# Products of constants in TensorE's waits, and four ahead of the turn of every attention head

## The chip, the core and the metric

The kernel runs on one core of a Trainium2 chip. A core has a matrix engine (TensorE; PE in the profile, PEld for its weight loads), a vector engine (DVE), a scalar engine (ACT), GpSimd (POOL) and SyncE (SP), which here issues the DMAs. TensorE reads from SBUF and writes to PSUM, which has 8 banks of 128 partitions x 512 float32. The metric is the device time of one execution in microseconds.

## The reference

One sequence of 256 latent tokens and 256 context tokens, width 1024, float32 throughout, goes through two transformer blocks, three mixers in all:

```
block 1:  h = modulate(rms_norm(x));  gated-delta mixer, both directions, 8 heads;  x += gate * y
          h = modulate(rms_norm(x));  gated MLP with a 3-tap convolution;           x += gate * y
          rms_norm
block 2:  layer 0: pooling mixer + windowed attention (8 query heads of 64, 2 key heads), then SwiGLU
          layer 1: spatial gating mixer (layer norm inside), then a mixture of 8 experts, top 2
          each half: x = layer_norm(ALPHA * x + (1 + g) * y)
attention, per head: s = q k^T / 8 + alibi + mask;  m = max(s, sink)
          p = exp(s - m) / (sum exp(s - m) + exp(sink - m));  out = p v
```

## The kernel before

The program is a chain of blocks (`nc.Block`), each with one instruction list per engine written by hand; every engine arrives at a block's end before any goes on. In a block the engines wait for each other by counting semaphores. Activations lie transposed in SBUF, features on the partitions and tokens along the rows. Weights come through SyncE in 2 MB tiles into a ring of five slots, and TensorE gives a slot back when it has read it.

**Normalisation** (`class Norm`, L368 and on) stands at the head of six blocks besides the first and the last. ACT squares the eight slices of the input (L421), TensorE multiplies a matrix of ones by the squares into PSUM bank 7 (L410; for a layer norm it first does the same with the input into bank 6, L406), DVE adds epsilon (L452), ACT takes the root (L425), DVE inverts it (L454) and multiplies slice by slice (L456), ACT applies scale and shift slice by slice (L434). The block's first products need slice k of that output, so TensorE's next instruction after L410 waits for L434.

**Blocks named below.** `gdn_project` opens with 32 products of 32 columns (L573). `gdn_heads` opens with `decays(0)` (L801, L802), which waits for two products of GpSimd (L1011). `ffn` multiplies the up halves (L1315) and the down tiles (L1328) and ends with eight updates by DVE. The normalisation of the next block starts behind that end. `Route.on_tensor` takes the router's products (L1809), turns the tokens (L1815), counts (L1822), and the experts' tokens are then gathered by L2156; the experts' weights are loaded from when the order of experts is known.

**Attention** (`attention`, L1626 and on). Four steps per head: `scores(h)` (L1645, TensorE), the maximum (L1688 to L1691, DVE) and the exponentials (L1715, L1717, ACT), `invert(h)` (L1696 to L1699, DVE: a diagonal matrix of the inverse sums), `turn(h)` (L1655, TensorE: transposes and scales), a copy (L1723, ACT), and `weigh(h)` (L1665, TensorE). On TensorE the order is turn(h), scores(h + 2), weigh(h - 1); on DVE it is front(h + 1), invert(h). turn(h) waits for invert(h), which stands behind front(h + 1), which waits for scores(h + 1), which stands behind turn(h - 1). Banks 0 to 5 are used.

In the profile a float32 product is two records (a transpose one), so "x8" are four products.

Of the kernel before, what the change touches and what calls it, by code (L numbers as in the profile page):

```python
# [215 lines left out]
class Core:  # L216
# [21 lines left out]
    def take(self, *shape):  # L238
# [9 lines left out]
            a = a.rearrange("p (a b c d) -> p a b c d", a=shape[0], b=shape[1], c=shape[2])  # L248
        return a

    def const(self, name):
        return self.consts[:, CCOLS[name]]

# [113 lines left out]
class Norm:  # L367
# [2 lines left out]

    def __init__(self, core, src, y, stat, eps, centred, out, affine, prepare=None, x=None, x_affine=None, after=None):
        self.after = after
        self.core, self.src, self.y, self.stat, self.eps, self.centred = core, src, y, stat, eps, centred
        self.out, self.affine, self.prepare, self.x, self.x_affine = out, affine, prepare, x, x_affine
        self.n = src.shape[2]
        self.warm = core.take(1)
        (self.squares_ready, self.sums_ready, self.mean_ready, self.centred_ready, self.var_ready, self.root_ready, self.y_ready, self.prepared,
         self.out_ready, self.x_ready, self.warmed, self.chain, self.prepare_chain) = (core.counted("norm_" + s) for s in (  # L380
             "squares", "sums", "mean", "centred", "var", "root", "y", "prepared", "out", "x", "warmed", "chain", "prepare_chain"))
        self.x_due = self.x_ready.at(KT)
# [19 lines left out]
    def sums_on_tensor(self, pe):  # L402
        core, nc, n = self.core, self.core.nc, self.n
        if self.centred:
            for k in range(KT):
                mm = nc.tensor.matmul(core.ps[:, 6, 0:n], core.const("ones"), self.src[:, k], start=(k == 0), stop=(k == KT - 1))  # L406
            mm.then_inc(self.mean_ready.up(1), 1)
        for k in range(KT):
            pe.wait_ge(*self.squares_ready.at(k + 1))
            mm = nc.tensor.matmul(core.ps[:, 7, 0:n], core.const("ones"), self.y[:, k], start=(k == 0), stop=(k == KT - 1))  # L410
        mm.then_inc(self.sums_ready.up(1), 1)

    def squares_on_scalar(self, act):
        nc = self.core.nc
# [122 lines left out]
def gdn_project(core, norm, late_landed, late, h, q, k, v, gate, raw, scalars):  # L537
# [22 lines left out]
    with nc.Block(no_gpsimd_drain=True) as block:  # L560
# [5 lines left out]
        @block.tensor  # L566
        def _(pe):
            mm = nc.tensor.matmul
            for c in range(CHUNKS):
                for kk in range(KT):  # L570
                    if c == 0:
                        pe.wait_ge(*norm.ready(kk))
                    last = mm(core.ps[:, 4, c * 32:(c + 1) * 32], h[:, kk, c * P:(c + 1) * P], w_ba[:, kk], start=(kk == 0), stop=(kk == KT - 1))  # L573
# [148 lines left out]
def gdn_heads(core, window, spare, b_mod, mod, q, k, v, gate, f_sc):  # L722
# [64 lines left out]
    with nc.Block(no_gpsimd_drain=True) as block:  # L787
# [5 lines left out]
        def _(pe):  # L793
# [87 lines left out]
            def beside(h, i):  # L881
# [8 lines left out]
                if h < HEADS:  # L890
# [6 lines left out]
                    if i == 0:  # L897
                        condition()

            decays(0)  # L900
            products(0)
            pe.wait_ge(*S["rt_clear"].at(1))
# [374 lines left out]
def ffn(core, name, norm, rhs, plan, act_buf, finish, side, conv=None, loads=()):  # L1277
# [12 lines left out]
    with nc.Block(no_gpsimd_drain=True) as block:  # L1290
# [13 lines left out]
        def _(pe):  # L1304
# [46 lines left out]
            down(tiles - 1)  # L1351
            pe.wait_ge(*S["act_used"].at(tiles))
            w.tell(pe.nop())

        @block.scalar
        def _(act):
# [53 lines left out]
def first_block(core, x, hall, mod, cond, window, cond2, ada_b, mods, early, middle, late, later):  # L1410
# [9 lines left out]
    def prepare1(done):  # L1420
# [13 lines left out]
    assert core.at <= mark_h  # L1434
    core.at = mark_work
    norm1 = Norm(core, hall, sq, stat, EPS, False, h, lambda k: [
        (slice(0, TC), g1[:, k, 1:2], mod1[:, k, 1:2]), (slice(TC, TALL), g1[:, k, 0:1], mod1[:, k, 0:1])], prepare1)
    late_landed = core.sem("late_landed")
    opening(core, early, middle, late, late_landed, cond, window, cond2, core.col("b_mod")[:, 0:16], mod1, buf, norm1)
    gdn_project(core, norm1, late_landed, len(late), h, q, k, v, gate, raw, scalars)  # L1440
# [185 lines left out]
def attention(core, qt, kt, vrow, dist, mix):  # L1626
# [11 lines left out]
    with nc.Block(no_gpsimd_drain=True) as block:  # L1638
        @block.tensor
        def _(pe):  # L1640
# [27 lines left out]

            scores(0)
            scores(1)  # L1670
            for h in range(Q_HEADS):
                turn(h)
                if h + 2 < Q_HEADS:
                    scores(h + 2)
# [107 lines left out]
class Route:  # L1782
# [18 lines left out]
    def on_tensor(self, pe):  # L1801
# [20 lines left out]
                mm = nc.tensor.matmul(core.ps[:, 1, at * EXPERTS:(at + 1) * EXPERTS], m, self.rank[:, s], start=(n == 0), stop=(n == len(parts) - 1))  # L1822
        mm.then_inc(self.counted.up(1), 1)
        pe.wait_ge(*self.copied.at(4))

    def on_vector(self, dve):
        core, nc = self.core, self.core.nc
# [501 lines left out]
def second_block(core, x, mods, consts2, out, early_at, cond2, ada_b):  # L2329
# [50 lines left out]
            core.cols[:, first:first + 14 * P], set_slots, spare, residual(core, x, mods[1], 40, moe_in))  # L2380
    core.at = mark
    g, b = core.col("ln_g", 4, KT), core.col("ln_b", 4, KT)
    store(core, x, Norm(core, x, sq, stat, LN_EPS, True, x, lambda k: [(slice(0, T), g[:, 3, k:k + 1], b[:, 3, k:k + 1])]), out)
    core.at = base


# [107 lines left out]
```

## Time and profile before

| | |
|---|---|
| median of 3 runs | 2269.96 us (2267.83 to 2269.97) |
| the profiled execution's own time | 2270.03 us |
| its span, first to last instruction | 2268.0 us |
| TensorE busy | 2056.9 us, 91% |
| DVE, ACT, GpSimd busy | 617.2, 340.4, 217.3 us |
| mean granted TensorE clock | 0.947 |
| HBM traffic | 549 MB, 242 GB/s over the span |

The granted clock is what the chip lets TensorE have, as a share of 2.4 GHz. In the windows of this trace it is 1.00 or 0.50 (1.2 GHz), or a mean of these where it changes inside the window. It is listed for idle stretches too. What counts for the time is how much of TensorE's work that others wait for falls into stretches at 0.50.

### The profile page before, as it was taken

Reading aid. Unit: us, or ns where it says so; the run is one execution under the profiler, and the core shown is the slowest. Engines: PE = TensorE matmul, PEld = TensorE weight load, DVE = VectorE, ACT = ScalarE, POOL = GpSimd, SP = SyncE. Lnnn points to the kernel's source line nnn. Section 1 sums busy time; section 2 is a strip of 40 time slices with the busy share of each in tenths; the row PEclk is TensorE's granted clock in tenths of the full one; section 3 lists DMA queues with packets and bytes.
Section 4 is the critical chain, followed back from the end, with each engine's and each line's share of the span. In section 5 each row is a group of like instructions: output and inputs, shape, how many; then the busy total and the mean of one; then the engine's idle time right before and its main releaser. Section 6 shows DMA issues by size and latency. Waiting matters only on the chain. (4 is left out here: it accounts for less than half of the span.)

```text
span 2268.0 us, 28309 instructions
## 1 busy us (share of the span) xinstructions
PE 2056.9 (91%) x12146; PEld 1292.4 (57%) x12146; DVE 617.2 (27%) x1265; ACT 340.4 (15%) x743; POOL 217.3 (10%) x228
## 2 busy tenths in 40 slices
PE   5999799989999888899989879998999899989886
PEld 3745577777888665788878653333333333333433
DVE  1554266653444312333320330010000000000102
ACT  3312233321000122100011220000000000000001
POOL 0110777710000010100001010000000000000000
PEclk8999999999999996999999979999999999999998
DMA  9222222216665430457551039999899989998893
GB/s 405 80 74 75 75 81 77 81 64 239 245 278 218 195 112 1 181 234 290 223 204 38 0 164 393 400 424 428 348 401 423 428 343 401 422 429 369 334 386 151
DMA packets 40907, 550.82 MB, mean 243 GB/s; under 512 B 4560, under 2 KB 6736, under 8 KB 6992
## 3 DMA queue, kind: packets, MB, share of 16 engines
q1 hardware_dynamic: 40784, 549.02, 59.1%
q8 instruction: 96, 1.57, 0.3%
q14 instruction: 27, 0.22, 0.0%
HBM read 547.96 MB, written 1.05 MB: 242 GB/s over the span
## 5 line engine op out<-in xcount | busy, mean ns | idle before, releaser
L1315 PE MATMUL ps<-arena,ring 128*128 128x256 f32 x1408 | 321.3, 386 | 15.0 <-ACT arena L434 8.1
L1315 PEld LDWEIGHTS ps<-arena,ring 128*128 128x128 f32 x1408 | 272.1, 194 | 58.3 <-issue 8.8
L2098 PE MATMUL ps<-ring,arena 128*64 128x512 f32 (+1 forms) x608 | 243.7, 557 | 0.0
L2097 PE MATMUL ps<-ring,arena 128*64 128x512 f32 (+1 forms) x544 | 215.4, 552 | 21.1 <-DMA ring<-weights 20.4
L2097 PE MATMUL ps<-arena 128*64 128x512 f32 (+1 forms) x480 | 189.2, 550 | 10.9 <-DMA arena<-weights 8.2
L590 PE MATMUL ps<-arena,ring 128*128 128x256 f32 (+1 forms) x512 | 172.4, 494 | 0.0
L2298 DVE TENSOR_TENSOR arena<-ps,arena 128x512 f32<-128x512 f32 (+1 forms) x32 | 20.0, 626 | 551.3 <-PE ps L2098 551.3
L2098 PE MATMUL ps<-arena 128*64 128x512 f32 (+1 forms) x416 | 161.8, 544 | 0.0
L1328 PE MATMUL ps<-arena,ring 128*128 128x256 f32 x704 | 159.4, 379 | 0.0
L2097 PEld LDWEIGHTS ps<-ring,arena 128*64 128x64 f32 x544 | 74.3, 140 | 143.4 <-issue 133.2
L495 PE MATMUL ps<-arena,ring 128*128 128x256 f32 x640 | 144.4, 388 | 8.8 <-ACT arena L434 4.1
L2131 PE MATMUL ps<-ring,arena 128*64 128x512 f32 (+1 forms) x688 | 139.6, 604 | 8.4 <-DMA ring<-weights 5.6
L1328 PEld LDWEIGHTS ps<-arena,ring 128*128 128x128 f32 x704 | 132.9, 189 | 20.2 <-issue 1.7
L2131 PE MATMUL ps<-arena 128*64 128x512 f32 (+1 forms) x656 | 132.5, 605 | 12.8 <-issue 6.9
L495 PEld LDWEIGHTS ps<-arena,ring 128*128 128x128 f32 x640 | 124.0, 194 | 29.0 <-issue 10.2
L2097 PEld LDWEIGHTS ps<-arena 128*64 128x64 f32 x480 | 65.1, 138 | 120.9 <-issue 113.0
L590 PEld LDWEIGHTS ps<-arena,ring 128*128 128x128 f32 x512 | 97.6, 193 | 63.7 <-issue 56.4
L1238 DVE SCALAR_TENSOR_TENSOR arena<-arena 128x512 f32<-128x512 f32 x168 | 126.1, 751 | 4.8
L464 POOL TENSOR_SCALAR arena<-arena 128x256 f32<-128x256 f32 x32 | 22.8, 726 | 828.9 <-DVE arena L456 828.9
L2131 PEld LDWEIGHTS ps<-ring,arena 128*64 128x64 f32 (+1 forms) x688 | 42.9, 130 | 98.7 <-issue 97.8
L2106 PE MATMUL ps<-ring,arena 128*32 128x512 f32 (+1 forms) x640 | 95.7, 530 | 0.0
L2131 PEld LDWEIGHTS ps<-arena 128*64 128x64 f32 (+1 forms) x656 | 40.9, 130 | 88.4 <-issue 88.3
(322 smaller groups left out, 2263.5 us busy)
## 6 DMA issues: line engine op xcount, KB each, us to landing
ring<-weights SPq DMA_DIRECT2D x154, 2048.0 KB, 13.7
arena<-weights SPq DMA_DIRECT2D x100, 2048.0 KB, 17.4
ring<-weights SPq DMA_DIRECT2D x6, 1024.0 KB, 5.0
arena<-tokens SPq DMA_DIRECT2D x1, 2048.0 KB, 19.1
arena<-consts SPq DMA_DIRECT2D x1, 1572.0 KB, 14.3
ring<-weights SPq DMA_DIRECT2D x1, 1536.0 KB, 6.6
arena<-params SPq DMA_DIRECT2D x1, 1410.0 KB, 10.9
arena<-tokens SPq DMA_DIRECT2D x1, 1024.0 KB, 32.0
```

What stands on the lines that cost most here:

```text
L464: self.core.nc.gpsimd.tensor_scalar(self.x[:, k], self.y[:, k], scale, shift, ALU.mult, ALU.add).then_inc(self.x_ready.up(1), 1)
L495: mm = nc.tensor.matmul(core.ps[:, f % banks, 0:n], tile[:, k, f * P - c:f * P - c + P], rhs[:, k], start=(k == 0), stop=(k == KT - 1))
L590: last = mm(core.ps[:, f % 4, first:TALL], tile[:, kk, (f % 4) * P:(f % 4 + 1) * P], h[:, kk, first:TALL], start=(kk == 0), stop=(kk == KT ...
L1238: ins = self.core.nc.vector.scalar_tensor_tensor(acc, tile, c, acc, ALU.mult, ALU.add)
L1315: mm = nc.tensor.matmul(core.ps[:, f % banks, half * T:(half + 1) * T], tile[:, k, j * P:(j + 1) * P], rhs[:, k], start=(k == 0), stop=(k ...
L1328: mm = nc.tensor.matmul(acc(m), tile[:, j, m * P:(m + 1) * P], act_buf[:, f % 2], start=(f == 0 and m % 2 == 0), stop=(f == tiles - 1), sk ...
L2097: first = mm(bank[0:64, 0:t.cols], tokens[:, k], wa[:, k], start=(k == 0), stop=(k == KT - 1))
L2098: last = mm(bank[64:128, 0:t.cols], tokens[:, k], wb[:, k], start=(k == 0), stop=(k == KT - 1))
L2106: ins = [mm(G[32 * j:32 * j + 32, 0:t.cols], tokens[:, k], four[j][:, k], start=(k == 0), stop=(k == KT - 1)) for j in range(4)]
L2131: last = mm(out[strip * t.width:(strip + 1) * t.width], a, rows[ab][:, j, half * 512:(half + 1) * 512], start=begins, stop=ends)
L2298: nc.vector.tensor_tensor(act[:, 0:t.cols], U[:, 0:t.cols], silu[:, 0:t.cols], ALU.mult).then_inc(S["act_ready"], 1)
```

## The change

A helper issues n products of two constants (`ones` and `incl0`, both 128 x 128) into a bank that nothing reads at that moment. Each overwrites the same 128 columns. None of them waits for anything or signals anything; they stand in TensorE's list, so what is behind them starts after them.

```
+    def keep_busy(self, n, bank=4):
+        for _ in range(n):
+            self.nc.tensor.matmul(self.ps[:, bank, 0:P], self.const("ones"), self.const("incl0"), start=True, stop=True)
...
 class Norm:
-    def __init__(self, core, src, y, stat, eps, centred, out, affine, prepare=None, x=None, x_affine=None, after=None):
-        self.after = after
+    def __init__(self, core, src, y, stat, eps, centred, out, affine, prepare=None, x=None, x_affine=None, pause=13, after=None):
+        self.after, self.pause = after, pause
...  sums_on_tensor
         mm.then_inc(self.sums_ready.up(1), 1)
+        core.keep_busy(self.pause)
...  gdn_project, ahead of L573
+            core.keep_busy(10, 7)
...  gdn_heads
+            core.keep_busy(9, 0)
             decays(0)
...  ffn, its end
             w.tell(pe.nop())
+            core.keep_busy(12, 0)
...  first_block: norm1 = Norm(..., prepare1, pause=0)
...  attention
             scores(0)
             scores(1)
+            core.keep_busy(15, 6)
             for h in range(Q_HEADS):
+                core.keep_busy(4, 6)
                 turn(h)
...  Route.on_tensor, its end
         pe.wait_ge(*self.copied.at(4))
+        core.keep_busy(16, 2)
...  second_block: the last Norm(..., pause=0)
```

It adds 10 + 9 + 2 x 12 + 6 x 13 + 15 + 8 x 4 + 16 = 184 products to TensorE's list and changes nothing on the other engines.

TensorE's list in the attention block before, from scores(0) and scores(1) (L1645) to the turn of head 3 (L1655); L1665 is `weigh`:

```order
L1645 MATMUL ps<-arena 128x256 x4
L1655 MATMUL ps<-arena 128x128 x4
L1645 MATMUL ps<-arena 128x256 x2
L1655 MATMUL ps<-arena 128x128 x4
L1645 MATMUL ps<-arena 128x256 x2
L1665 MATMUL ps<-arena 64x256 x2
L1655 MATMUL ps<-arena 128x128 x4
L1645 MATMUL ps<-arena 128x256 x2
L1665 MATMUL ps<-arena 64x256 x2
L1655 MATMUL ps<-arena 128x128 x4
```

The same stretch now, where every line is 9 further down and L254 is `keep_busy`:

```order
L1654 MATMUL ps<-arena 128x256 x4
L254 MATMUL ps<-arena 128x128 x19
L1664 MATMUL ps<-arena 128x128 x4
L1654 MATMUL ps<-arena 128x256 x2
L254 MATMUL ps<-arena 128x128 x4
L1664 MATMUL ps<-arena 128x128 x4
L1654 MATMUL ps<-arena 128x256 x2
L1674 MATMUL ps<-arena 64x256 x2
L254 MATMUL ps<-arena 128x128 x4
L1664 MATMUL ps<-arena 128x128 x4
```

Nineteen products stand ahead of the first turn, and four between the work of one head and the turn of the next. The second place is TensorE's list at the end of block 1 and the start of block 2. Before (L1328 the last down tile, L410 the sums of squares, L1547 the first projection):

```order
L1328 MATMUL ps<-arena,ring 128x256 x8
L1290 UNCONDITIONAL_BRANCH
L1539 UNCONDITIONAL_BRANCH
L410 MATMUL ps<-arena 128x256 x8
L1547 MATMUL ps<-ring,arena 128x512 x16
```

And now:

```order
L1336 MATMUL ps<-arena,ring 128x256 x8
L254 MATMUL ps<-arena 128x128 x12
L1298 UNCONDITIONAL_BRANCH
L1548 UNCONDITIONAL_BRANCH
L415 MATMUL ps<-arena 128x256 x8
L254 MATMUL ps<-arena 128x128 x13
L1556 MATMUL ps<-ring,arena 128x512 x16
```

Twelve products stand at the end of the FFN's block, and thirteen between the sums of squares and the first product that needs the normalised input. That second place is the same in all six normalisations.

## Rows read from the trace of the kernel before

**Rows 1.** Page part 2, granted clock of TensorE in tenths, 40 slices of 56.7 us

```profile
PEclk8999999999999996999999979999999999999998
```

**Rows 2.** Timeline of PE: start us, us, engine, line, names, records, idle before

```profile
832.21 3.73 PE L1567 MATMUL ps<-ring,arena 128*128 128x128 f32 x32
...
49.90 10.88 PE L573 MATMUL ps<-arena 128*128 128x32 f32 x50 [0.34 <-ACT arena L434]
```

**Rows 3.** Timeline of ACT and PE around the first FFN's normalisation

```profile
534.33 4.04 ACT L434 ACTIVATE arena<-arena 128x256 f32<-128x256 f32 x8 [2.35 <-DVE arena L456]
...
535.07 10.26 PE L1315 MATMUL ps<-arena,ring 128*128 128x256 f32 x33 [4.01 <-ACT arena L434]
...
545.21 0.39 ACT L1366 ACTIVATE arena<-ps 128x256 f32<-128x256 f32 x1 [6.85 <-PE ps L1315]
```

**Rows 4.** Windows: us, busy (count) PE, PEld, DVE, ACT, POOL, granted clock, DMA share, GB/s

```profile
535.07:540.92 5.85, 5.85 (x14) 4.68 (x15) 2.12 (x8) 3.29 (x7) 0.00 (x0) 0.50 1.01 431
```

**Rows 5.** Timeline, PE and ACT after three other normalisations

```profile
794.93 11.50 PE L1547 MATMUL ps<-ring,arena 128*128 128x512 f32 x20 [4.00 <-ACT arena L434]
...
804.75 0.60 ACT L1579 ACTIVATE arena<-ps 128x512 f32<-128x512 f32 x1 [6.52 <-PE ps L1547]
...
937.94 8.26 PE L1315 MATMUL ps<-arena,ring 128*128 128x256 f32 x24 [4.08 <-ACT arena L434]
...
947.98 0.39 ACT L1372 ACTIVATE arena<-ps 128x256 f32<-128x256 f32 x1 [5.43 <-PE ps L1315]
...
1194.01 6.28 PE L495 MATMUL ps<-arena,ring 128*128 128x256 f32 x15 [4.08 <-ACT arena L434]
...
1200.54 0.39 ACT L2363 ACTIVATE arena<-ps 128x256 f32<-128x256 f32 x1 [1.94 <-PE ps L495]
```

**Rows 6.** Timeline of PE in the attention stage

```profile
843.27 1.14 PE L1645 MATMUL ps<-arena 64*128 64x256 f32 x8 [0.91 <-PEq L1602]
...
848.64 2.07 PE L1655 MATMUL ps<-arena 128*128 128x128 f32 x8 [4.23 <-DVE arena L1699]
...
883.76 2.07 PE L1645 MATMUL ps<-arena 64*128 64x256 f32 x4
...
885.77 1.97 PE L1665 MATMUL ps<-arena 128*64 128x256 f32 x4
...
888.39 2.08 PE L1655 MATMUL ps<-arena 128*128 128x128 f32 x8 [0.65 <-DVE arena L1699]
...
892.29 1.24 PE L1655 MATMUL ps<-arena 128*128 128x128 f32 x8
...
893.46 1.84 PE L1665 MATMUL ps<-arena 128*64 128x256 f32 x8
```

**Rows 7.** Windows in the attention stage

```profile
845.00:848.00 3.00, 0.00 (x0) 0.00 (x0) 2.77 (x8) 1.81 (x6) 0.00 (x0) 1.00 0.00 0
...
849.00:892.00 43.00, 37.20 (x104) 23.57 (x103) 14.70 (x46) 14.99 (x43) 0.00 (x0) 0.50 0.00 1
```

**Rows 8.** Timeline of PE, idle stretches of other lengths

```profile
784.42 6.51 PE L410 MATMUL ps<-arena 128*128 128x256 f32 x16 [5.46 <-ACT arena L421]
...
1179.57 5.20 PE L406 MATMUL ps<-arena 128*128 128x256 f32 x16 [3.66 <-PEq L1290]
...
589.04 5.23 PE L1315 MATMUL ps<-arena,ring 128*128 128x256 f32 x16 [2.38 <-DMA ring<-weights]
...
1074.93 5.25 PE L1315 MATMUL ps<-arena,ring 128*128 128x256 f32 x23 [1.76 <-DMA ring<-weights]
```

**Rows 9.** Timeline, start of the gated-delta heads

```profile
243.82 1.97 PE L801 MATMUL ps<-arena 128*128 128x512 f32 x2 [3.17 <-POOL arena L1011]
...
247.65 1.04 POOL L1034 TENSOR_TENSOR arena<-arena 128x512 f32<-128x512 f32 x1 [0.66 <-PE ps L802]
```

**Rows 10.** Timeline of PE, routing and the first expert product

```profile
1321.43 7.45 PE L1809 MATMUL ps<-arena 128*128 128x8 f32 x32 [3.99 <-ACT arena L434]
...
1350.19 1.08 PE L2097 MATMUL ps<-ring,arena 128*64 128x512 f32 x1 [2.35 <-DMA ring<-weights]
```

More of the change, by code:

```diff
@@ L249, in take, with keep_busy @@
         return a
+    def keep_busy(self, n, bank=4):
+        for _ in range(n):
+            self.nc.tensor.matmul(self.ps[:, bank, 0:P], self.const("ones"), self.const("incl0"), start=True, stop=True)
     def const(self, name):
@@ L367, with __init__ @@
 class Norm:
-    def __init__(self, core, src, y, stat, eps, centred, out, affine, prepare=None, x=None, x_affine=None, after=None):
-        self.after = after
+    def __init__(self, core, src, y, stat, eps, centred, out, affine, prepare=None, x=None, x_affine=None, pause=13, after=None):
+        self.after, self.pause = after, pause
         self.core, self.src, self.y, self.stat, self.eps, self.centred = core, src, y, stat, eps, centred
@@ L411, in sums_on_tensor @@
         mm.then_inc(self.sums_ready.up(1), 1)
+        core.keep_busy(self.pause)
     def squares_on_scalar(self, act):
@@ L568, in _ @@
             mm = nc.tensor.matmul
+            core.keep_busy(10, 7)
             for c in range(CHUNKS):
@@ L898, in beside @@
                         condition()
+            core.keep_busy(9, 0)
             decays(0)
@@ L1353, in _ @@
             w.tell(pe.nop())
+            core.keep_busy(12, 0)
         @block.scalar
@@ L1436, in first_block @@
     norm1 = Norm(core, hall, sq, stat, EPS, False, h, lambda k: [
-        (slice(0, TC), g1[:, k, 1:2], mod1[:, k, 1:2]), (slice(TC, TALL), g1[:, k, 0:1], mod1[:, k, 0:1])], prepare1)
+        (slice(0, TC), g1[:, k, 1:2], mod1[:, k, 1:2]), (slice(TC, TALL), g1[:, k, 0:1], mod1[:, k, 0:1])], prepare1, pause=0)
     late_landed = core.sem("late_landed")
@@ L1670, in _ @@
             scores(1)
+            core.keep_busy(15, 6)
             for h in range(Q_HEADS):
+                core.keep_busy(4, 6)
                 turn(h)
@@ L1824, in on_tensor @@
         pe.wait_ge(*self.copied.at(4))
+        core.keep_busy(16, 2)
     def on_vector(self, dve):
@@ L2382, in second_block @@
     g, b = core.col("ln_g", 4, KT), core.col("ln_b", 4, KT)
-    store(core, x, Norm(core, x, sq, stat, LN_EPS, True, x, lambda k: [(slice(0, T), g[:, 3, k:k + 1], b[:, 3, k:k + 1])]), out)
+    store(core, x, Norm(core, x, sq, stat, LN_EPS, True, x, lambda k: [(slice(0, T), g[:, 3, k:k + 1], b[:, 3, k:k + 1])], pause=0), out)
     core.at = base
```

## The prediction, on record before the changed kernel was run

> **What bounds the kernel now.** I read the page's clock line first. TensorE is busy 91% of the span, and most slices have their clock at 9 tenths or more [rows 1], so the loss of clock lies in short stretches. I then asked for the granted clock in windows of 2 us over the whole span and, where it was 0.50, for the timeline. The pattern is the same throughout: a wait of TensorE, the clock at 0.50, and behind it a few us of real work at 0.50. After the first FFN's normalisation TensorE was idle 4.01 us, started at 535.07 [rows 3], and worked to 540.92 at 0.50, all 5.85 us of it busy [rows 4]. The largest stretch is attention: 43 us at 0.50, with TensorE busy 37.2 us of them [rows 7]. In the expert stage TensorE mostly waits for weights, and the change puts nothing there.
>
> So the question at each place is whether the added products end before the wait does, whether the clock then stays at 1.00, and whether the work behind is what the stage waits for.
>
> **What one added product takes.** At clock 1.00 sixteen products of 128x128 took 3.73 us (32 records): 0.233 each. At 0.50, 25 products with full weights took 10.88 us: 0.435 each; the four of a turn took 2.08 us: 0.52 each [rows 2, 6]. I use 0.23 at 1.00 and 0.435 at 0.50.
>
> **Six normalisations, 13 products each.** 13 x 0.23 = 3.0 us in a wait of 4.0 to 4.1 us [rows 3, 5]. The sums of squares before it end at 1.00 and the products follow at once, so about 1.0 us stays idle. Does the clock stay up over it? A DMA wait of 1.76 us left it up (23 records in the 5.25 us behind it), one of 2.38 us did not (16 records in 5.23 us) [rows 8]. 1.0 is shorter than both, so I take it that it does. What is gained is then bounded by ACT, which hands over a slice every 4.04 / 8 = 0.505 us [rows 3]. A 256-column product takes 5.85 / 7 = 0.84 us at 0.50 (14 records in rows 4), so 0.42 at 1.00, less than a slice: the eighth ends 0.42 us after ACT's last slice (534.33 + 4.04 = 538.37), at 538.8. Eight more take 3.4 us, so ACT's copy L1366, the consumer, starts at about 542.3 and not at 545.21: 2.9 us [rows 3]. The same reckoning for the others [rows 5]: second FFN, 947.98 - 937.94 = 10.04 us from first product to consumer, against 7.2 at full clock: 2.8. Layer 1's mixer needs 8 products: 6.54, against 3.8: 2.7. Layer 0's inputs have 512 columns and are not bounded by ACT: 9.82 us, against 8 x 0.84 + 0.1 = 6.8: I take 2.9, since the last two of its eight were already fast. Together 11.3 us.
>
> The other two do less. In the router's normalisation the work behind it is 32 records with 8 columns in 7.45 us [rows 10]. If the clock held, the last slice (about 3.4 us after the start, as above) and eight more products at half of 0.435 would end at 5.6, so up to 1.8. But products of 32 columns ran back to back for 10 us at 0.50 without raising it [rows 2], so narrow products may not hold it either. I take 0.8. In the spatial gate transposes and DVE alternate; I take 0, between 0 and the 2.9 of a full case.
>
> **The ends of the two FFNs, 12 products each.** 12 x 0.23 = 2.8 us. Layer 1: the wait was 3.66 and keeps 0.9, so the sums L406 run at 1.00. They took 5.20, the same 16 records at 1.00 take about 3.7 (8 x 0.42 and the tail): 1.5 us. Layer 0: the wait was 5.46 and keeps 2.7, which is longer than the 2.38 that lost the clock [rows 8]. I take 0; if it holds, 6.51 - 3.7 = 2.8 us.
>
> **The heads of the gated-delta mixer, 9 products.** 9 x 0.23 = 2.1 in a wait of 3.17, of which the first part is the block's end. The two 512-column products then take half, but GpSimd waited only 0.66 us for them and its own chain goes on from there: 0.66 [rows 9].
>
> **Ahead of the projection, 10 products.** The clock is already down there: 10 x 0.435 = 4.4 us. The products behind wait for ACT until 49.90 [rows 2] and are short, so they catch up: 0. If the ten raised the clock and it stayed, half of 10.88 us would be gained; with 32-column products behind them I doubt it. Bounds: +1 and -5.4.
>
> **The router's end, 16 products.** 3.7 us (7.0 at 0.50) ahead of the gathers. The first expert product waited 2.35 us for its weights [rows 10], which hides that: 0, at most +2 if the gathers end later than the weights.
>
> **Attention.** TensorE was idle 4.23 us before the first turn with the clock at 1.00 to 848.00, and from 849 all was at 0.50 [rows 6, 7]. 19 x 0.23 = 4.4: the first turn starts 0.15 late, at full clock. A head's loop is then turn, scores of the next head but one, and DVE's part, which ends with the next turn. At 0.50 that is 2.08 + 2.0 (883.76 to 885.77) + 2.56 (from 885.83 to 888.39) = 6.62, and (888.39 - 848.64) / 6 = 6.62 too: so TensorE's clock is in the loop with 4 us per head. At 1.00 a turn takes 1.1 (892.29 to 893.46 is 1.17), scores 1.0: 1.1 + 1.0 + 2.56 = 4.66, which is 1.96 less, six times 11.8. The four products lie in DVE's 2.56: weigh 0.92 (1.84 for two) + 4 x 0.23 = 1.84, so 0.7 is left. After the last turn but one, turn + weigh + 4 products = 2.95, against 892.29 - 888.39 = 3.90: 0.95. Together 11.8 + 0.95 - 0.15 = 12.6 us.
>
> **Sum.** 11.3 + 0.8 + 1.5 + 0.66 + 12.6 = 26.9. The profiled execution's own time is 2270.03 us, 0.07 over the median: 2243.
>
> **A rule weighed.** TensorE was busy in 37.2 of attention's 43 us and its clock stayed at 0.50 [rows 7], so the added products must keep it from falling rather than lift it. The Trainium skill ("TensorE: Matmul & The Clock Gate", section "A second HAM failure mode: psum-queue depth-cycling") tells of a kernel that idles briefly between groups of products while it goes round the PSUM banks, and whose clock swings between its levels. By that rule attention would swing, which is rival B below; the heads of the gated-delta mixer, whose slices stand at 9 [rows 1], speak against it.
>
> **Rivals.**
> A. The products do not hold the clock and only take time; slower. In the normalisations they still fit, and nothing is gained. In attention the loop becomes TensorE's own: 2.08 + 2.0 + 1.97 + 4 x 0.435 = 7.8 against 6.62, seven times 1.2, and 19 x 0.435 = 8.3 us in a wait of 4.23 in the worst case: +8 to +12, 2280. It decides from the point where a loop's products exceed 6.62 us, and in a normalisation where one product takes over 4.01 / 13 = 0.31 us. For it: nothing in this trace shows products of constants in a wait. Against it: the row of sixteen 128x128 products ran to its end at 1.00 [rows 2]. 5%.
> B. All holds but attention, where scores use 64 of the array's 128 rows and weigh 64 of its columns, and 0.7 us of each loop stays idle. The clock falls there, the added products lift it again for a while, and of 12.6 us some 0 to 3 are left: 2254. 15%.
> C. The FFNs hand the gain back to the weights: TensorE waited 2.38 us for a DMA at 589.04 [rows 8]. If that DMA is not issued earlier, 2.9 + 2.8 are lost: 2249. Against it: SyncE issues it behind waits for DVE's and TensorE's progress, which move along. 8%.
> D. More than forecast: the clock holds in layer 0's wait (2.8) or through the projection (5.4) or the gate: 2236. 8%.
> E. The change does nothing on balance: the clock is held behind the normalisations (11.3), and attention, at 0.50 throughout, gives as much back (8 to 12): 2270. 3%.
>
> **How the numbers follow.** Forecast 61%, B 15%, C 8%, D 8%, A 5%, E 3%. The forecast's own spread is 2239 to 2248 (a lost clock behind one normalisation costs 3 us, two DMA waits at the edge may go either way by 1.7). The range takes in B to 2256 and D to 2235 and leaves out A and E and B's end. Within 0.2% (4.5 us) is what cannot be told from no change: faster 92%, same 3%, slower 5%.
>
> **What would show it.** Granted clock 1.00 in the windows behind the normalisations and through attention; turns 4.6 to 4.7 us apart; idle of about 1.0 us between the thirteenth product and the first real one; L434 as the releaser still; 184 more products at 0.21 to 0.24 us. Mean clock above 0.96. Turns at 6.6 us or more, or thirteen products that take over 4 us, would make it wrong. The expert stage, from the first weight issue on, should keep its length.

## The result, and the profile after

The changed kernel takes 2246.45 us (median of 4 runs, 2243.73 to 2248.80) against 2269.97 (4 runs, 2267.83 to 2271.00): ratio 0.9894, 95% interval 0.9877 to 0.9912. It is 23.5 us faster. The prediction was 2243, with 2235 to 2256 as its range. The profiled execution of the changed kernel took 2248.8 us, with a span of 2246.7 and a mean granted clock of 0.966 (0.947 before).

All stages below are measured in the two profiles, from the start of one stage's first product to the start of the next's, so that they add up to the difference of the spans, -21.3 us.

| stage | before | after | difference |
|---|---|---|---|
| start to the mixer's heads | 243.82 | 244.39 | +0.57 |
| heads | 252.03 | 252.70 | +0.67 |
| end of the heads, output projection | 31.48 | 29.46 | -2.02 |
| first FFN, with the first group behind its normalisation | 249.35 | 247.33 | -2.02 |
| layer 0: sums and normalisation | 10.51 | 9.42 | -1.09 |
| layer 0: input projections, pooling | 48.34 | 45.66 | -2.68 |
| **attention** | **52.81** | **40.66** | **-12.15** |
| second FFN | 241.63 | 237.99 | -3.64 |
| layer 1: both sums and normalisation | 14.44 | 12.94 | -1.50 |
| layer 1: input projection | 59.26 | 56.82 | -2.44 |
| spatial gate | 13.59 | 13.48 | -0.11 |
| layer 1: output projection | 28.87 | 30.55 | +1.68 |
| router to first weight load | 16.09 | 16.98 | +0.89 |
| first expert product to last | 897.55 | 899.38 | +1.83 |
| all others (seven) | 108.23 | 108.94 | +0.71 |

The page's clock line of the changed kernel; each digit is a slice of the span:

```profile
PEclk8999999999999999999999979999999999999998
```

Beside [rows 1] the digit of attention (the sixteenth) is now 9, and the 7 further right, routing and the first expert products, has stayed. That line is too coarse for more, so windows of the changed kernel follow. The first covers attention, the second the output projection of layer 1, the third the router (columns as in [rows 4]):

```profile
837.00:877.00 40.00, 35.89 (x222) 26.91 (x219) 18.62 (x56) 20.77 (x57) 0.00 (x0) 1.00 0.00 1
1254.00:1257.00 3.00, 3.00 (x9) 2.38 (x8) 0.00 (x0) 0.00 (x0) 0.00 (x0) 0.50 0.00 0
1299.00:1316.00 17.00, 16.86 (x81) 16.46 (x81) 8.42 (x41) 4.57 (x9) 2.83 (x6) 0.52 0.10 21
```

Attention was at 0.50 [rows 7] and is at 1.00 throughout. The projection was at 1.00 at its start before and is at 0.50 now. The router is at 0.50, as it was, after a start at full clock in both.

The timeline of TensorE, and one row of ACT, in the changed kernel (L254 is the added products, L1323 the FFN's first products, L415 and L411 the sums, L1664 the turn, L1654 scores, L1674 weigh, L1820 the router, L2109 the experts; a row that reaches the end of the window asked for is cut there, as at 534.30 here and in a few rows of later fences):

```profile
530.12 3.06 PE L254 MATMUL ps<-arena 128*128 128x128 f32 x26
534.30 10.99 PE L1323 MATMUL ps<-arena,ring 128*128 128x256 f32 x48 [1.11 <-ACT arena L440]
...
541.93 0.38 ACT L1375 ACTIVATE arena<-ps 128x256 f32<-128x256 f32 x1 [4.32 <-PE ps L1323]
...
776.30 2.92 PE L254 MATMUL ps<-arena 128*128 128x128 f32 x24
781.63 5.41 PE L415 MATMUL ps<-arena 128*128 128x256 f32 x16 [2.41 <-ACT arena L427]
...
846.85 1.16 PE L1664 MATMUL ps<-arena 128*128 128x128 f32 x8 [1.46 <-DVE arena L1710]
847.94 1.13 PE L1654 MATMUL ps<-arena 64*128 64x256 f32 x4
849.00 1.08 PE L1674 MATMUL ps<-arena 128*64 128x256 f32 x4
850.01 1.16 PE L254 MATMUL ps<-arena 128*128 128x128 f32 x8
851.61 1.16 PE L1664 MATMUL ps<-arena 128*128 128x128 f32 x8 [0.45 <-DVE arena L1710]
...
1157.23 3.69 PE L411 MATMUL ps<-arena 128*128 128x256 f32 x16 [0.59 <-PEq L1298]
...
1296.74 7.45 PE L1820 MATMUL ps<-arena 128*128 128x8 f32 x32 [1.09 <-ACT arena L440]
1309.99 6.38 PE L254 MATMUL ps<-arena 128*128 128x128 f32 x32
1326.54 1.09 PE L2109 MATMUL ps<-ring,arena 128*64 128x512 f32 x1 [5.80 <-DMA ring<-weights]
```

Read it from the brackets. Thirteen products took 3.06 us and left 1.11 of the wait; the consumer L1375 starts 7.63 us after the first product, where it was 10.14 [rows 3]. A turn follows the last at 4.76 us (851.61 - 846.85), where it was 6.62 [rows 6]. The sums at 1157.23 are at full speed (3.69, 5.20 before, [rows 8]); those at 781.63 are not quite (5.41, 6.51 before): the clock fell behind 2.41 us of idleness. The router's row is the old one to the digit (7.45, [rows 10]).

### The profile page after: what moved, and what is told of

Read it like the earlier page. It is cut to its first block and busy times, and to the rows that moved or that the text cites. A ratio compares the mean times of both kernels' runs of the same rounds, so it can differ in the third digit from the quotient of the medians.

```text
span 2246.7 us, 29044 instructions
## 1 busy us (share of the span) xinstructions
PE 2072.1 (92%) x12514; PEld 1314.9 (59%) x12514; DVE 617.2 (27%) x1265; ACT 340.8 (15%) x743; POOL 217.0 (10%) x228
## 5 line engine op out<-in xcount | busy, mean ns | idle before, releaser
L1323 PE MATMUL ps<-arena,ring 128*128 128x256 f32 x1408 | 314.8, 381 | 10.0 <-DMA ring<-weights 7.7
L1323 PEld LDWEIGHTS ps<-arena,ring 128*128 128x128 f32 x1408 | 265.8, 190 | 52.7 <-DMA ring<-weights 9.3
L2110 PE MATMUL ps<-ring,arena 128*64 128x512 f32 (+1 forms) x608 | 249.0, 567 | 0.0
L2109 PE MATMUL ps<-ring,arena 128*64 128x512 f32 (+1 forms) x544 | 219.1, 560 | 22.1 <-DMA ring<-weights 21.4
L2109 PE MATMUL ps<-arena 128*64 128x512 f32 (+1 forms) x480 | 190.6, 553 | 11.1 <-DMA arena<-weights 8.4
L2109 PEld LDWEIGHTS ps<-ring,arena 128*64 128x64 f32 x544 | 75.3, 142 | 147.5 <-issue 137.3
L1336 PE MATMUL ps<-arena,ring 128*128 128x256 f32 x704 | 159.4, 379 | 0.0
L501 PE MATMUL ps<-arena,ring 128*128 128x256 f32 x640 | 141.6, 382 | 6.3 <-PEq L1755 3.2
L1336 PEld LDWEIGHTS ps<-arena,ring 128*128 128x128 f32 x704 | 132.9, 189 | 20.2 <-issue 1.7
L2143 PE MATMUL ps<-ring,arena 128*64 128x512 f32 (+1 forms) x688 | 136.8, 595 | 7.2 <-DMA ring<-weights 3.5
L2109 PEld LDWEIGHTS ps<-arena 128*64 128x64 f32 x480 | 65.4, 139 | 122.5 <-issue 114.6
L501 PEld LDWEIGHTS ps<-arena,ring 128*128 128x128 f32 x640 | 121.2, 191 | 26.3 <-issue 7.4
L597 PEld LDWEIGHTS ps<-arena,ring 128*128 128x128 f32 x512 | 97.0, 192 | 63.5 <-issue 56.4
L2143 PEld LDWEIGHTS ps<-arena 128*64 128x64 f32 (+1 forms) x656 | 41.6, 131 | 91.0 <-issue 91.0
```

The source lines that it names most:

```text
L501: mm = nc.tensor.matmul(core.ps[:, f % banks, 0:n], tile[:, k, f * P - c:f * P - c + P], rhs[:, k], start=(k == 0), stop=(k == KT - 1))
L597: last = mm(core.ps[:, f % 4, first:TALL], tile[:, kk, (f % 4) * P:(f % 4 + 1) * P], h[:, kk, first:TALL], start=(kk == 0), stop=(kk == KT ...
L1323: mm = nc.tensor.matmul(core.ps[:, f % banks, half * T:(half + 1) * T], tile[:, k, j * P:(j + 1) * P], rhs[:, k], start=(k == 0), stop=(k ...
L1336: mm = nc.tensor.matmul(acc(m), tile[:, j, m * P:(m + 1) * P], act_buf[:, f % 2], start=(f == 0 and m % 2 == 0), stop=(f == tiles - 1), sk ...
L2109: first = mm(bank[0:64, 0:t.cols], tokens[:, k], wa[:, k], start=(k == 0), stop=(k == KT - 1))
L2110: last = mm(bank[64:128, 0:t.cols], tokens[:, k], wb[:, k], start=(k == 0), stop=(k == KT - 1))
```

## The experiments

The theory (theory 1 in the expectations): TensorE's wait costs clock, the clock costs only where TensorE is what a stage waits for, and each place gains by itself. Stage lengths come from each kernel's one profile. Short stages with the same products in them mostly agree to 0.05 us from profile to profile, or take one of two lengths, with the clock kept or lost. Long ones do not agree: over the fourteen profiles the first FFN takes 243.6 to 250.9 us, the second 237.4 to 241.8, the heads 252.0 to 255.0, and the start up to the heads 240.8 to 244.4, with no edit that would say so. Whole times are medians and mostly spread by 2 to 4 us to either side within one kernel. So short stages decide below, and a long one is read by its rows.

### Attention alone

Every count but attention's is 0:

```
-    ... x_affine=None, pause=13, after=None):   # and keep_busy(10, 7), (9, 0), (12, 0), (16, 2)
+    ... x_affine=None, pause=0, after=None):    # all to 0
```

> Only the added products of attention (15 and 8 times 4), none elsewhere. Theory 1, the gain is a sum of stages that each keep their clock: attention's stage (first scores to the first product of the projection behind it) takes 40.7 us as in the changed kernel, against 52.8 before, every other stage is as before, and the time is 2270 - 12.1 = 2258 (2255 to 2261). Rival, attention keeps its clock only because the stages ahead hand it over at full clock or in another phase: the stage is 46 us or longer and the time 2264 or more.

2257.35 us (2255.50 to 2259.26), ratio 0.9935 [0.9913, 0.9957]. Attention's stage took 40.65 us. Theory 1 holds for attention: it gives its own gain without the others. That every other stage is as before did not come true in this profile: the heads took 255.02 instead of 252.03, the first FFN 245.76 instead of 249.35, the second 239.06 instead of 241.63, layer 1's input projection 58.01 instead of 59.26 and its output projection 30.55 instead of 28.87. And in two later kernels with this very attention code the stage took 43.1 us, so what lies ahead of it can matter.

### All but attention

```
-            core.keep_busy(15, 6)      # and keep_busy(4, 6)
+            core.keep_busy(0, 6)       # both to 0
```

> All added products but those of attention. Theory 1: the attention stage is back at 52.8 us with its clock at 0.50, all others are as in the changed kernel, and the time is 2246.5 + 12.1 = 2258.6 (2255 to 2262). Rival, the stages are not independent (a clock lost in one place moves the next): the two halves' gains do not add up to 23.5 us, by 4 us or more.

2259.35 us (2254.45 to 2260.43), ratio 0.9943 [0.9921, 0.9965]. Attention's stage was 53.54 us, turns 6.62 apart. The two ratios lose 0.65% and 0.57%, 1.22% together, and the change gives 1.06%: the difference, 3.6 us of 2270, is inside the intervals of the three. The halves add up as far as this can tell, which does not exclude the 4 us that the rival asks for. In this profile layer 0's sums took 7.74 us instead of 9.42, with the same twelve products ahead of the same wait of 2.4 us: there the clock stayed.

### Attention without the four

```
-                core.keep_busy(4, 6)
+                core.keep_busy(0, 6)
```

> The changed kernel without the four products ahead of each turn; the fifteen before the first turn stay. Theory 1, the four hold the clock in the loop: without them TensorE is busy 3.2 of 4.76 us of a loop, the clock falls within two or three heads, turns go from 4.76 to 6.6 us apart, the stage is 48 to 52 us. Rival, once up the clock stays by the real products alone, and the fifteen are what matters: turns stay 4.76 us apart and the stage stays at 40.7 us.

2257.64 us (one run). Timeline of TensorE in this kernel, then a window of it:

```profile
841.52 1.16 PE L1664 MATMUL ps<-arena 128*128 128x128 f32 x8 [0.69 <-DVE arena L1710]
842.61 1.13 PE L1654 MATMUL ps<-arena 64*128 64x256 f32 x4
846.29 1.66 PE L1664 MATMUL ps<-arena 128*128 128x128 f32 x8 [2.55 <-DVE arena L1710]
847.87 2.07 PE L1654 MATMUL ps<-arena 64*128 64x256 f32 x4
849.88 1.97 PE L1674 MATMUL ps<-arena 128*64 128x256 f32 x4
852.50 2.08 PE L1664 MATMUL ps<-arena 128*128 128x128 f32 x8 [0.65 <-DVE arena L1710]
```

```profile
847.00:887.00 40.00, 36.25 (x105) 22.44 (x104) 12.39 (x39) 14.43 (x41) 0.00 (x0) 0.53 0.00 0
```

The first loop ran at full clock. The second turn came after 2.55 us of idleness and is the one in which the row length grows from 1.16 to 1.66; scores behind it take 2.07 instead of 1.13, the next turn follows at 6.21 us and the later ones at 6.62, and the stage is 51.12 us. So the fifteen alone give one loop, and something has to fill the loops. It did not take two or three heads: the second loop, which has no weigh, lost it.

### Attention without the fifteen

```
-            core.keep_busy(15, 6)
+            core.keep_busy(0, 6)
```

> The changed kernel without the fifteen products before the first turn; the four ahead of each turn stay. The wait before the first turn is 3.3 us and the clock falls in it or just behind it. Theory 1, the four products per head at 0.50 fill TensorE wholly: loops of about 7.8 us, until the clock comes back within one or two heads and the rest runs at 4.76: stage 43 to 48 us. Rival, the clock never comes back, as in the kernel before: turns 7.8 us apart, stage 60 us, slower than before.

2255.74 us (one run). Timeline of TensorE:

```profile
845.96 2.08 PE L1664 MATMUL ps<-arena 128*128 128x128 f32 x8 [3.14 <-DVE arena L1710]
...
852.59 2.08 PE L1664 MATMUL ps<-arena 128*128 128x128 f32 x8 [0.54 <-DVE arena L1710]
854.60 2.07 PE L1654 MATMUL ps<-arena 64*128 64x256 f32 x4
856.60 1.97 PE L1674 MATMUL ps<-arena 128*64 128x256 f32 x4
858.50 2.08 PE L254 MATMUL ps<-arena 128*128 128x128 f32 x8
860.37 1.80 PE L1664 MATMUL ps<-arena 128*128 128x128 f32 x8
862.09 1.13 PE L1654 MATMUL ps<-arena 64*128 64x256 f32 x4
863.15 1.08 PE L1674 MATMUL ps<-arena 128*64 128x256 f32 x4
864.16 1.16 PE L254 MATMUL ps<-arena 128*128 128x128 f32 x8
865.77 1.16 PE L1664 MATMUL ps<-arena 128*128 128x128 f32 x8 [0.45 <-DVE arena L1710]
```

The clock is down at the first turn. The loop from 852.59 is full, with no idle bracket, and 7.78 us long, which is the price rival A of the prediction gave (7.8). At 860.37 the clock comes back: that loop takes 5.40 us and the later ones 4.76. The stage took 46.16. Without the four it never came back (above, and in the kernel before); with them it did after two heads. The four both hold the clock and, at a price of slow loops, recover it.

### Two and eight per head

```
-                core.keep_busy(4, 6)
+                core.keep_busy(2, 6)     # the other kernel: keep_busy(8, 6)
```

> Two products ahead of each turn instead of four, the fifteen stay. Of a loop of 4.76 us TensorE is then idle for 0.9 us instead of 0.45. Theory 1, it is the length of the idle stretch that matters and 0.9 us is short: turns stay 4.76 us apart from the third on and the stage is 40.7, or 43.2 with one fall in the second loop. Rival, the four are needed in every loop: turns 6.6 us apart, stage 50 us.

> Eight products ahead of each turn instead of four. They take 8 x 0.23 = 1.84 us beside weigh's 1.0 in the 2.5 us that the vector engine takes from scores to the next turn. Theory 1, what exceeds it is paid in full: loops of 5.1 to 5.3 us instead of 4.76, and the first turn 0.9 us late: stage 43.5 to 45. Rival, the products hide beside the vector engine's part as the four do: stage 40.7 to 41.6.

Two: 2246.38 us (one run), stage 42.23. The turns are 4.76, 6.18, 5.38 and then 4.76 us apart. Timeline of TensorE, second loop and a later one:

```profile
845.01 1.33 PE L1664 MATMUL ps<-arena 128*128 128x128 f32 x8 [1.90 <-DVE arena L1710]
846.27 2.07 PE L1654 MATMUL ps<-arena 64*128 64x256 f32 x4
...
856.57 1.16 PE L1664 MATMUL ps<-arena 128*128 128x128 f32 x8 [0.89 <-DVE arena L1710]
857.66 1.13 PE L1654 MATMUL ps<-arena 64*128 64x256 f32 x4
```

An idle stretch of 0.89 us per loop keeps the clock as well as one of 0.45. The loss came once, at the second turn, and the row there shows 1.90 us of idleness.

Eight: 2248.57 us (one run), stage 43.28, turns 4.94 to 5.05 apart behind the first loop. From the third turn on there is no idle bracket ahead of a turn any more:

```profile
858.47 1.13 PE L1654 MATMUL ps<-arena 64*128 64x256 f32 x4
859.52 1.08 PE L1674 MATMUL ps<-arena 128*64 128x256 f32 x4
860.53 2.05 PE L254 MATMUL ps<-arena 128*128 128x128 f32 x16
862.42 0.83 PE L1664 MATMUL ps<-arena 128*128 128x128 f32 x6
```

What exceeds the vector engine's part is paid in full, 0.2 us per loop. I had priced a loop at 5.1 to 5.3 and the stage at 43.5 at least: both a little too high, the direction as in theory 1, and the rival's 40.7 to 41.6 is out.

### Six and twenty-two products in the normalisations

```
-    ... x_affine=None, pause=13, after=None):
+    ... x_affine=None, pause=6, after=None):     # the other kernel: pause=22
```

> Six products instead of thirteen in each of the six normalisations: TensorE is then idle for 2.6 us ahead of the first real product instead of 1.1. Theory 1, the length of the idle stretch decides and 2.4 us is near the edge: some of the six lose their clock and some keep it, the first group of products behind takes 7.6 us or 9.5 to 10 in the two FFNs, total loss of 4 to 9 us in the stages behind. Rival, any product in the wait holds the clock: stages stay as in the changed kernel within 0.5 us.

> Twenty-two products instead of thirteen in each of the six normalisations, 22 x 0.23 = 5.1 us in a wait of 4.1: TensorE reaches the first real product 1.0 us late. Theory 1, that product is released by the scalar engine slice by slice at 0.505 us and the product takes 0.42, so TensorE catches up only 0.6 us over the seven that follow: each of the six places costs 0.3 to 0.9 us, 3 to 5 us together. Rival, added products are free anywhere ahead of paced work: 0.

Timeline of TensorE around the first FFN's normalisation, with six:

```profile
530.02 1.50 PE L254 MATMUL ps<-arena 128*128 128x128 f32 x12
534.18 6.00 PE L1323 MATMUL ps<-arena,ring 128*128 128x256 f32 x25 [2.67 <-ACT arena L440]
```

and with twenty-two:

```profile
529.90 5.07 PE L254 MATMUL ps<-arena 128*128 128x128 f32 x44
534.81 5.37 PE L1323 MATMUL ps<-arena,ring 128*128 128x256 f32 x24
```

Six: 2245.24 us (one run). 2.67 us were left idle and the clock stayed here; it fell behind the second FFN's and layer 1's normalisation, each after 2.75 us, where the stages are 1.0 and 1.3 us longer than in the changed kernel. That is 2.3 us, not the 4 to 9 I expected, and its one run is 1.2 us faster than the changed kernel's median: the six are not shown to be worse. In this profile the start and the first FFN are also 3.6 and 3.8 us shorter than in the changed kernel's, and the heads with their end 3.5 us longer, which nothing in the edit explains.

Twenty-two: 2254.94 us (one run). The first real product comes 0.65 to 0.82 us later at each of the six places, 4.4 us together, but the products behind it catch up: in the first FFN the consumer comes 7.20 us after the first product instead of 7.63, in the second 7.13 instead of 7.56, at layer 0's inputs 7.07 instead of 7.14, and layer 1's input projection is 0.43 shorter. That leaves a cost of 0.2 to 0.7 us at each of these four, 1.5 us together. At the other two the clock was kept for longer: the router's first products took 5.25 us instead of 7.45, and the gate 11.52 instead of 13.48, which is more than the 0.8 us that each came late. So the cost of 3 to 5 us that I expected is not what makes this run 8.5 us longer than the changed kernel's median. By the stages it is attention, which lost its clock once, in the second loop, and took 43.12 (2.5 us more), the second FFN (3.8 more; it waited 1.61 and 1.94 us for weights and lost its clock behind the second wait) and the experts (1.6 more); why there is not shown.

### No products at the end of routing

```
-        core.keep_busy(16, 2)
+        core.keep_busy(0, 2)
```

> The changed kernel without the sixteen products at the end of routing. Theory 1: they start at clock 0.50 and took 6.4 us, the gathers then ran at full clock and only waited longer (5.8 us) for the weights, so from the first load to the first expert product it stays 12.7 us and nothing is lost without them; the stage router to first load stays at 16 to 17 us. What is open is whether the experts' stage (899.4 us in the changed kernel, 897.6 before) comes back to 897.5: if the longer wait made the clock fall later and more expert products ran at 0.50, it does.

2242.86 us (one run). The gathers ran at 0.50 (3.70 and 3.73 us, timeline of TensorE in this kernel), and the first expert product still came 12.82 us after the first load:

```profile
1312.93 3.70 PE L2168 MATMUL ps<-arena 128*128 128x96 f32 x16 [5.90 <-DVE arena L2279]
1317.21 3.73 PE L2168 MATMUL ps<-arena 128*128 128x96 f32 x16 [0.58 <-ACT arena L2230]
1323.43 1.09 PE L2109 MATMUL ps<-ring,arena 128*64 128x512 f32 x1 [2.49 <-DMA ring<-weights]
```

12.82 is the changed kernel's figure too: the sixteen made the gathers twice as fast and the wait for the weights 5.80 instead of 2.49 us, nothing else. The router's stage up to the first load kept its 16.98 us as well. The experts' stage was 897.00 here and 899.38 there, as theory 1 would have it, but the theory does not stand: the last kernel below has no such products and 899.30, and the kernel with all but attention has them and 897.46. What moves that stage by 2 us stays open.

### More of the same: two tries

The first adds in four places:

```
-            core.keep_busy(12, 0)
+            core.keep_busy(20 if conv else 12, 0)
...  spatial gate
+                if g == 4:
+                    core.keep_busy(7, 4)
...  the gate's end
+            core.keep_busy(10, 0)
...  router, behind each of its first seven products
+                if s == 0 and k < KT - 1:
+                    core.keep_busy(1, 4)
```

> The changed kernel with more of the same in four places it left open: 20 instead of 12 products at the end of the first FFN (wait of 5.46 us, 2.4 of it left idle), 7 between the two groups of transposes in the spatial gate (wait of 1.9 us), 10 at the gate's end (wait of 3.2 us), one beside each of the router's first seven products. Theory 1, each place where the clock is held gives its own gain: layer 0's sums 5.4 to 3.7 (1.7 us), the projection after the gate 30.55 to 28.9 (1.7 us), the router 17.0 to about 15 (1.9 us): 2246.5 - 5.3 = 2241. Rival, the clock falls there all the same, or the gains are given back in the expert stage, which waits for weights: 2246 or more.

2251.96 us (2241.94 to 2253.53), ratio 0.9903 [0.9874, 0.9933]. Not better. The gate (12.34) and the projection behind it (28.86) gained as expected, 2.8 us together. The router's clock fell all the same, with the added products in its way (17.26). And the twenty at the FFN's end held up the block's end:

```profile
779.88 4.70 PE L254 MATMUL ps<-arena 128*128 128x128 f32 x40
...
786.80 5.41 PE L415 MATMUL ps<-arena 128*128 128x256 f32 x16 [2.23 <-ACT arena L427]
```

The wait of 5.46 us in [rows 8] is two waits: DVE's 3.2 us of updates up to the block's end, and then ACT's squares. ACT starts the second only when TensorE has arrived. Products beyond the first part push everything, and 2.23 us were idle behind them, where it was 2.41 with twelve. Four further losses in this profile are at places that these edits do not touch: the heads at 254.36 us (252.70 in the changed kernel), their end with the output projection at 31.26 (29.46), the first FFN at 250.92 (247.33) and attention at 43.13 (40.66). They make 9.5 us together, more than the gain that was looked for. So this run does not tell what the four edits are worth as a whole.

The second try puts eight products behind the block's end instead, nine ahead of the second turn, 16 in the normalisations, and none in the router:

```
-    ... x_affine=None, pause=13, after=None):
+    ... x_affine=None, pause=16, after=None):
...  even_inputs, first instruction of TensorE; the gate's two places as above
+            core.keep_busy(8, 4)
...
-                core.keep_busy(4, 6)
+                core.keep_busy(9 if h == 1 else 4, 6)
...
-        core.keep_busy(16, 2)
+        core.keep_busy(0, 2)
```

> The changed kernel, with 16 instead of 13 products in the normalisations (3.7 us in a wait of 4.1), 9 instead of 4 ahead of the second turn of attention (that loop has no weigh, and 1.46 us of it stayed idle), 8 at the start of the block behind the first FFN, past the block's end (20 ahead of the end held the end up: 2.2 us of wait behind them all the same), 7 and 10 in the spatial gate, none at the end of routing. Theory 1, stage by stage: layer 0's sums with their normalisation 9.4 to 7.8, attention 40.7 every time, gate 13.5 to 12.0, the projection behind it 30.55 to 28.9, router to first load 17.0 to 16.1: 5.7 us less than the changed kernel on the same chip, 2241. Rival, other stages lose their clock in exchange and no more than 2 us is left.

> The changed kernel once more, beside the others on one chip, to read the runs' own spread stage by stage. Theory 1: where a stretch stays idle for over 1.4 us the clock may fall or not in an unchanged kernel: the stages of attention (40.7 or 43.1), layer 0's sums (9.4 or 7.8) and the mixer's heads (252 to 255) may differ from the first profile, all others agree within 0.3 us; median 2244 to 2250. Rival, each kernel has its own fixed pattern: all stages as in the first profile.

2245.19 us (6 runs, 2242.73 to 2249.42), ratio 0.9891 [0.9873, 0.9910]. The changed kernel itself, once more on that chip: 2246.87 (6 runs, 2242.29 to 2248.84), ratio 0.9889 [0.9870, 0.9907]. The stages did what theory 1 said: layer 0's sums 7.70 instead of 9.42, gate 12.33 instead of 13.44, projection 28.87 instead of 30.55, router to first load 15.74 instead of 16.98, attention 40.65 in both. The place of the eight, timeline of TensorE:

```profile
774.83 2.92 PE L254 MATMUL ps<-arena 128*128 128x128 f32 x24
778.34 2.02 PE L254 MATMUL ps<-arena 128*128 128x128 f32 x16 [0.59 <-PEq L1298]
780.19 3.69 PE L415 MATMUL ps<-arena 128*128 128x256 f32 x16
```

That is 5.7 us in stages, and the spans differ by 3.9 (2242.1 and 2246.0): 1.9 us went into the second FFN, 0.9 into the wait for the first weights. The medians differ by 1.7 us, less than either kernel's spread. So the second try is not shown to beat the changed kernel: of the 5.7 us expected, no more than 2 are left, as the rival in its expectation had it.

The repeat's profile has all its stages within 0.6 us of the first profile's. Its own expectation, that the same kernel would show either length in the three named stages, did not show in this one profile; the runs' spread of 6.5 us is there all the same.

## Why the prediction was right, and where it was not

**Attention, 12.6 predicted, 12.15 measured** (and 12.16 with attention alone). The loop came to 4.76 us against 4.66: 1.09 from the turn to scores, 1.13 for scores to their end and 2.54 from there to the next turn. The prediction had 1.1 + 1.0 + 2.56, so the term that was too small is scores, taken to the next row and not to their end. The idle rest of a loop was 0.45 and not 0.7.

**Normalisations, 11.3 for four.** From first product to consumer: first FFN 10.14 to 7.63, 2.51 (predicted 2.9); second 10.04 to 7.56, 2.48 (2.8); layer 0 9.82 to 7.15, 2.67 (2.9); layer 1 6.53 to 4.62 for its first group, 1.91, and 2.44 by the whole stage, since there the consumer waited for ACT's own table load (2.7). That is 10.1, so the prediction had 1.2 too much: the mis-sized step is the reckoning from ACT's last slice, which came out 0.35 to 0.43 us short in the first three. The mechanism was as forecast, with 1.11 to 1.19 us of idleness against about 1.0. The sizes hold for this pair of profiles. With attention alone, where these places are as before, the second FFN's consumer came after 8.89 us and not 10.04, and layer 1's input projection took 58.01 and not 59.26: there the clock came back sooner. Against that profile the four gain 7.5 us.

**Ends of the FFNs.** Layer 1: 1.5 predicted, 1.50 measured. Layer 0: 0 to 2.8, taken as 0; it was 1.09, as the clock fell during the sums and came back in them. With the same edit it was 2.8 in one other profile (all but attention, 7.74 against 10.51); in nine profiles, this one among them, the sums took 5.41 us. What I had not seen is that this wait has a block's end in it.

**The heads, 0.66**: 0.58 by GpSimd's row (3.83 us after the first product before, 3.25 now). The whole stage is 0.67 longer in the changed kernel's profile all the same, so the gain is not seen beyond that row. By the rows, the next product behind a wait for GpSimd (L908 before, L916 now) comes 10.3 us after the first instead of 10.9, but TensorE has been idle for 6.50 us ahead of it instead of 5.40, and the weight-fed products behind it take 3.64 us at 0.50 instead of 2.81. 16 us after the first product the lead of 0.6 us is a lag of 0.6.

**Ahead of the projection, 0**, as forecast: the row of 32-column products behind the ten takes 10.88 us as before and still starts at a release by ACT. The gate, taken as 0, gave 0.11.

**The router, 0.8 predicted, 0 measured, and then a loss of 0.9.** This step failed. The clock fell within the first 2 us of the narrow products, as before (means of 0.89 now and 0.78 before over these 2 us, 0.50 behind), and now also stayed down through the counting products, which took 2.30 us instead of 1.40, and the sixteen added ones (window 1299 to 1316, 0.52). The counting is the loss of 0.9; it is there without the sixteen too. I had doubted it and then counted half of it. With 22 products the row took 5.25 us but began 0.76 late, so it ended at 6.0 against the 5.6 reckoned, and with the counting slow again the router's part up to the first load, late start included, was 0.55 us shorter than before and not 1.8: the size was too high too.

**What the sum did not have.** The output projection of layer 1 lost 1.68 us. Its row in the kernel before and in the changed one (timelines of TensorE):

```profile
1279.72 27.96 PE L495 MATMUL ps<-arena,ring 128*128 128x256 f32 x128 [2.83 <-PEq L1744]
```

```profile
1253.34 29.64 PE L501 MATMUL ps<-arena,ring 128*128 128x256 f32 x128 [3.20 <-PEq L1755]
```

The clock stayed over 2.83 us of idleness and fell over 3.20. The stretch at the end of the heads gained 2.02 without any edit near it. Both lengths, 28.9 and 30.55, and 29.46 and 31.2 to 31.8, occur in the kernels of this study with no edit at those places; in the longer of the second pair the projection runs its first 3 to 4 us at 0.50. The sum of my terms was 26.9; the edited places gave 12.15 + 10.10 + 1.50 + 1.09 + 0.58 - 0.89 = 24.5. The spans differ by 21.3, so 3.2 us net went elsewhere: +1.83 in the expert stage, +1.68 in this projection, +1.25 in the heads and +0.6 at the start are the largest losses, -2.02 and -1.2 (at the end of the heads and inside the second FFN) the largest gains. What made the clock stay or fall at these places is open. So it is in part luck that the sum came within 3.5 us: several places that it did not have moved by 1 to 2 us each, to either side.

**Other readings.** That TensorE mostly waits for weights in the expert stage does not fit the trace before: it shows as busy for 834.5 of the stage's 897.6 us. No term of the sum rests on it. Of the signs named, the expert stage did not quite keep its length (+1.83), the turns are 4.76 and not 4.6 to 4.7 us apart, and of the 184 products the ten and the sixteen met a clock that was down, and took 0.46 and 0.40 us each.

**Rivals.** B's mechanism exists: in two profiles (22 products, and the first try) attention lost its clock once, in the loop of the second turn behind 1.46 us of idleness, and the added products brought it back after one slow loop, for 2.5 us and not the 10 that B had. The swing that the Trainium skill ("TensorE: Matmul & The Clock Gate", section "A second HAM failure mode: psum-queue depth-cycling") tells of does not show in the changed kernel: its window over attention stands at 1.00. A's loop of 7.8 us was seen (7.78), but only until the clock rose. C came true in part. The first FFN's two waits for weights, in the changed kernel:

```profile
586.82 7.20 PE L1323 MATMUL ps<-arena,ring 128*128 128x256 f32 x32 [3.44 <-DMA ring<-weights]
...
673.47 8.88 PE L1323 MATMUL ps<-arena,ring 128*128 128x256 f32 x32 [3.29 <-DMA ring<-weights]
```

Both were 2.38 us before, so 1.97 of the 2.51 us gained at the start went back to the weights. The stage is 2.02 shorter all the same because the clock stayed over the 3.44 us, where it had fallen over 2.38 [rows 8]. Nine profiles with thirteen products there have 246.8 to 250.9 us for this stage, and the one with attention alone, which has none, has 245.8: so a gain of the first FFN as a whole is not shown. The second FFN kept what it gained at its start, and one of its waits for weights shrank from 1.76 to 0.52 us; with thirteen products it took 237.4 to 240.1 us, without them 239.1 and 241.6.

## What to carry to other kernels

Look for idle stretches of TensorE with the clock at 0.50 behind them, and ask whether the work behind is what the stage waits for: in a loop whose length is TensorE's latency plus another engine's, the clock gives back half of TensorE's share (4.0 us of 6.62 here). Fill a wait up to its shortest known length and no further: in a loop, products beyond what fitted cost what they exceeded in every turn of it, and a wait that has a barrier in it is as short as its part before the barrier. Place them so that no loop is left out; the second head, which lacked one step, was the weak spot.

## What the runs showed of the hardware

Whether the clock survives an idle stretch is not settled by its length alone. Over 1.03 to 1.19 us it stayed at each of the six normalisations with thirteen products in the changed kernel (at the router it fell later, among the narrow products). Over 1.46 us (second turn) it stayed in five profiles, the changed kernel's among them, and fell in two. Over 2.4 us (layer 0) it fell in nine profiles with the twelve products and stayed in one. With six products it stayed over 2.67 us in the first FFN and fell over 2.75 us in the second. In the first FFN it fell over 2.38 us in the kernel before and stayed over 3.44 us in the changed one. Only ahead of layer 1's output projection do the fourteen profiles sort by length: seven with 2.85 us or less kept the clock (projection 28.9 us), seven with 3.06 or 3.20 us lost it (30.55).

Products of constants held the clock like any others: through 40 us of attention at 1.00 only 0.9 us in each 4.76 were theirs. And a clock that was down came back in a loop that was full: never in the seven turns of the kernel before with 0.65 us or more idle ahead of each, but after two heads once the added products filled the loop.
